# A decoder trunk's last pair of dilated heads: its merge, transposes and gate moved into the output stage

## The chip, the cores and the metric

One Trainium2 chip, one of its cores. The metric is the device time of one execution in microseconds (us); the number quoted for a kernel is the median of several runs.

## What is computed

One layer of a decoder trunk on 2,048 tokens of 1,024 features, all in float32. Cut to what matters:

```python
h = layer_norm(x, ln0_g, ln0_b)
proj = h @ w_in                      # 1024 -> qa, ka, va, qb, kb, vb (512 each), gate (1024)
ya = dilated_mixture(qa, ka, va, rel_bias)   # 8 heads of 64: for dilation 1, 4, 16 a banded softmax
                                             # attention with output o_c and log-denominator lse_c;
                                             # ya = sum_c softmax(lse)_c * o_c
yb = stick_breaking(qb, kb, vb)              # 8 heads of 64
y = concat([ya, yb], axis=-1) * silu(gate)   # 2048 x 1024
out = y @ w_out + b_out
return layer_norm(ALPHA * h + out, ln_g, ln_b)
```

## The kernel before

The kernel has four blocks, one after the other: front (first norm, projections), stick (stick-breaking heads), dilated (dilated heads) and output. A block of instructions is left by all engines together. Its products are exact to float32 by three passes: each operand is split into a high part (a copy rounded to the matrix format, mostly by ScalarE) and a low part (the difference, by VectorE), and high x high, high x low and low x high are summed in PSUM.

**Dilated block** (`dilated_phase`, from line 1141). Four pairs of heads; the two heads of a pair (`par` 0 and 1) share the 128 rows of one k-step of the later output product: pair p is k-step p, the stick heads are k-steps 4 to 7. One head has 20 bunches, for dilation 16, 4 and 1 in this order. For every bunch TensorE makes scores, VectorE their bias and maximum (L1499), ScalarE the exponentials (L1439), TensorE transposes them (L1384) and multiplies by the values (L1401, L1402), and VectorE writes the result into `rows` (L1517). GpSimd reorders q and k of the next head (casts, L681). As dilations 16 and 4 leave their results in another order of tokens, SP moves them: dilation 16 through memory in two steps (`move_second`, L1290 and L1295), dilation 4 by 16 small transfers (`move_first`, L1302), both into `moved`. Then the three results are weighed (`weigh_maxima`, `weigh_sums`, small operations of VectorE with one exponential of ScalarE) and merged: GpSimd makes three products and two sums into `y_pos` (L1617, L1619, L1621). For a finished pair, TensorE transposes `y_pos` in four chunks of 512 tokens (L1412), VectorE multiplies them by the gate (L1555), and SP stores them into `y_d` (L1268).

The order of the work is written out by hand, as a program for each engine, with semaphores between them. All pairs but the last do the weighing and the gating during the next pair. For the last head the weighing comes at the block's end (`LAST_WEIGH`), the merge is made by VectorE in four chunks (`merge_last`, L1567, L1570), each with its transposes, gate and store behind it, and SP ends the block with `finish(PAIRS - 1)`, which waits until the stores have landed.

**Output block** (`output_phase`, from line 1657). 16 token tiles of 128 tokens, 8 k-steps, two halves of 512 columns, three passes: 48 matmuls a tile (L1765), 768 in all. The first four tiles are worked k-step by k-step, as the parts of w_out (512 KB each) are loaded (L1715, four slots) and split (ScalarE L1785, VectorE L1816). From the fifth tile on, a tile takes its eight k-steps in one go. y is loaded tile by tile (L1704, four slots `SLOTS`), split by ScalarE (L1791, which from the fifth tile on waits for the products of the tile four before) and VectorE (L1811). For tile n VectorE adds the base (L1834: residual and bias, made from x by L1823 and L1826), takes the statistics (L1838, L1842), makes the base of tile n + 2, splits y of tile n + 4, and normalises tile n (L1851, L1854) with the reciprocal root from GpSimd (L1752, L1754). SP stores the tile (L1719).

Of the kernel before, what the change touches and what calls it, by code (L numbers as in the profile page):

```python
# [9 lines left out]
ALU = mybir.AluOpType  # L10
# [633 lines left out]
class HeadTiles:  # L644
# [18 lines left out]
    def add_others(self, nc, stack):  # L663
# [5 lines left out]
        self.q_hi_res = {1: m.sb("q_hi_res4", [P, T], F32R), 2: m.sb("q_hi_res16", [P, T], F32R)}  # L669
        self.q_lo_res = {1: m.sb("q_lo_res4", [P, T], F32R), 2: m.sb("q_lo_res16", [P, T], F32R)}  # L670
# [470 lines left out]
def dilated_phase(nc, heads, a_stored, all_stored, b_stored, all_y_stored, qk_hi_d, qk_lo_d, gate_d, va_d, toe_d, ident, y_d):  # L1141
# [53 lines left out]
    LAST_WEIGH = 4  # L1195
# [5 lines left out]
    with ExitStack() as stack:  # L1201
        m = Memory(nc, stack)
        heads.add_others(nc, stack)
        k_both, q_hi2, q_lo0, bias = heads.k_both, heads.q_hi2, heads.q_lo0, heads.bias
        v = [m.sb(f"va{c}", [P, TB, 2 * DH], F32R) for c in range(3)]
# [5 lines left out]
        rows = m.ring("rows", 2, [P, 3, NTILE, ROW])  # L1211
        moved = m.sb("moved", [P, 2, NTILE, ROW])
        neg_m = m.sb("neg_m", [P, NTILE])
        diff = m.sb("diff", [P, 3, NTILE])
        weight = m.sb("weight", [P, 3, NTILE])
        den = m.sb("den", [P, 3, NTILE])
        factor = m.sb("factor", [P, 3, NTILE])
        y_pos = m.sb("y_pos", [P, TB, P])
        term = m.sb("term", [P, TB, DH])
        gate = m.sb("gate_a", [P, T])  # L1220
# [6 lines left out]
        gate_loaded = m.sem("gate_a_loaded")  # L1227
# [4 lines left out]
        second_moved, rows_back = m.sem("second_moved"), m.sem("rows_back")  # L1232
# [5 lines left out]
        last_step, last_merged = m.sem("last_step"), m.sem("last_merged")  # L1238
# [5 lines left out]
        MOVES = 16 * (1 + P // 32 * DILATIONS[1])  # L1244
        block = stack.enter_context(nc.Block())

        def run_turns(eng, one_step):

            for s in range(STEPS):
                one_step(0, None, s)  # L1250
            with eng.Fori(1, PAIRS) as it:
                for s in range(STEPS):
                    one_step(it, it - 1, s)
            for s in range(STEPS, STEPS + max(LAG_O, LAST_WEIGH + 2)):
                one_step(PAIRS - 1, None, s)

        @block.sync
        def _(sp):
# [46 lines left out]
            def head(it, par, last=False):  # L1305
# [36 lines left out]
            finish(PAIRS - 1)  # L1342

        @block.tensor
        def _(pe):
# [59 lines left out]
            def transpose_pair(pair, last_pair=False):  # L1405
                pe.wait_ge(merged, 1 + at(pair, 2, 1 if last_pair else 2))
                for ch in range(NCH):
                    if last_pair:
                        pe.wait_ge(last_merged, ch + 1)
# [17 lines left out]
            transpose_pair(PAIRS - 1, last_pair=True)  # L1427

        @block.scalar
        def _(act):  # L1430
# [31 lines left out]
            def one_step(it, before, s):  # L1462
# [13 lines left out]
                if s == STEPS + LAST_WEIGH:  # L1476
                    exp_weights(it, 1)
# [4 lines left out]
        def _(dve):  # L1482
# [74 lines left out]
            def merge_last(ch):  # L1557

                tiles = slice(4 * ch, 4 * ch + 4)
                out, part = y_pos[:, tiles, DH:P], term[:, tiles, :]  # L1560
                if ch == 0:
                    dve.wait_ge(merged, 2 * PAIRS)
                    dve.wait_ge(weigh_done, 2 * PAIRS)
                for c in range(3):
                    src = rows[1][:, 0, tiles, 0:DH] if c == 0 else moved[:, c - 1, tiles, 0:DH]
                    share = factor[:, c, tiles].unsqueeze(2).broadcast_to([P, 4, DH])
                    dve.tensor_tensor(out if c == 0 else part, src, share, ALU.mult).then_inc(last_step, 1)  # L1567
                    if c > 0:
                        dve.wait_ge(last_step, 4 * ch + 2 * c)
                        last = dve.tensor_tensor(out, out, part, ALU.add)  # L1570
                        if c == 1:
                            last.then_inc(last_step, 1)
                            dve.wait_ge(last_step, 4 * ch + 3)
                        else:
                            last.then_inc(last_merged, 1)

            def one_step(it, before, s):
# [8 lines left out]
                for after, small_sums in ((0, weigh_maxima), (1, weigh_sums)):  # L1586
# [4 lines left out]
                    if s == STEPS + LAST_WEIGH + after:  # L1591
                        small_sums(it, 1)
# [5 lines left out]
            for ch in range(NCH):  # L1598
                merge_last(ch)
                if ch > 0:  # L1600
                    apply_gate(PAIRS - 1, ch - 1)
            apply_gate(PAIRS - 1, NCH - 1)

        @block.gpsimd
        def _(pool):
# [48 lines left out]
            merge(PAIRS - 1, 0)  # L1654


def output_phase(nc, x, mv_all, rstd_all, y_d, w_out, ln0_g, ln0_b, b_out, ln_g, ln_b, out):
# [5 lines left out]
    SLOTS = 4  # L1663
    HALVES = D // CH
    RAW = 4
    with ExitStack() as stack:  # L1666
        m = Memory(nc, stack)
        wo_raw = m.ring("wo_raw", RAW, [P, D])
        wo_hi = m.sb("wo_hi", [P, KD, D], F32R)
        wo_lo = m.sb("wo_lo", [P, KD, D], F32R)  # L1670
        y_sb = m.ring("y_sb", SLOTS, [P, KD, P])
        y_hi = m.ring("y_hi", SLOTS, [P, KD, P], F32R)
        y_lo = m.ring("y_lo", SLOTS, [P, KD, P], F32R)
        base = m.ring("base", SLOTS, [P, D])
        u = m.ring("u", 2, [P, D])
        res = m.ring("res", 2, [P, D])
        g_res, b_res = m.sb("g_res", [P, D]), m.sb("b_res", [P, D])
        b_out_row = m.sb("b_out_row", [P, D])
        g_row, b_row = m.sb("g_row", [P, D]), m.sb("b_row", [P, D])
# [4 lines left out]
        acc = m.banks("out_ps", SLOTS * HALVES)  # L1684
        wo_loaded = m.sems("wo_loaded", RAW)
        y_loaded, x_loaded = m.sems("y4_loaded", SLOTS), m.sems("x4_loaded", SLOTS)
        res_rows_loaded, out_rows_loaded = m.sem("res_rows_loaded"), m.sem("out_rows_loaded")
        rows_scaled, rows_ready, neg_half_set = m.sem("rows_scaled"), m.sem("rows_ready"), m.sem("neg_half4_set")
        wo_hi_done, wo_split = m.sem("wo_hi_done"), m.sem("wo_split")
# [8 lines left out]

        @block.sync
        def _(sp):  # L1700
            def load_y(n):
                if n >= SLOTS:
                    sp.wait_ge(y_split, n - SLOTS + 1)
                sp.dma_start(y_sb[n % SLOTS][:], y_d[:, n * P:(n + 1) * P].rearrange("(k p) t -> p k t", p=P)) \  # L1704
                    .then_inc(y_loaded[n % SLOTS], 16)

            def load_x(n):
                if n >= SLOTS:
                    sp.wait_ge(sum_done, HALVES * (n - SLOTS + 1))
                sp.dma_start(base[n % SLOTS][:], x[n * P:(n + 1) * P, :]).then_inc(x_loaded[n % SLOTS], 16)  # L1710

            def load_wo(k):
                if k >= RAW:
                    sp.wait_ge(wo_split, k - RAW + 1)
                sp.dma_start(wo_raw[k % RAW][:], w_out[k * P:(k + 1) * P, :]).then_inc(wo_loaded[k % RAW], 16)  # L1715

            def store(n):
                sp.wait_ge(res_done, n + 1)
                sp.dma_start(out[n * P:(n + 1) * P, :], res[n % 2][:]).then_inc(stored[n % 2], 16)  # L1719

            load_y(0)
            load_wo(0)
            load_y(1)
            load_wo(1)
            load_y(2)
            load_y(3)
            for k in range(2, KD):
                load_wo(k)
            for row, src in ((g_res, ln0_g), (b_res, ln0_b), (b_out_row, b_out)):
                sp.dma_start(row[:], src.partition_broadcast(P)).then_inc(res_rows_loaded, 16)  # L1730
            for n in range(SLOTS):
                load_x(n)
            for n in range(SLOTS, 2 * SLOTS):
                load_y(n)
            for row, src in ((g_row, ln_g), (b_row, ln_b)):
                sp.dma_start(row[:], src.partition_broadcast(P)).then_inc(out_rows_loaded, 16)
            for n in range(TB):
                if n + SLOTS < TB:
                    load_x(n + SLOTS)
                if n + 2 * SLOTS < TB:  # L1740
                    load_y(n + 2 * SLOTS)
# [5 lines left out]
        def _(pool):  # L1747
            pool.memset(neg_half[:], -0.5).then_inc(neg_half_set, 1)
            pool.wait_ge(neg_half_set, 1)
            for n in range(TB):  # L1750
# [6 lines left out]
        def _(pe):  # L1757
            def products(n, k):

                for half in range(HALVES):  # L1760
                    if k == 0 and n >= SLOTS:
                        pe.wait_ge(sum_done, HALVES * (n - SLOTS) + half + 1)
                    cols = slice(half * CH, (half + 1) * CH)
                    for a, (y, w) in enumerate(((y_hi, wo_hi), (y_hi, wo_lo), (y_lo, wo_hi))):
                        last = pe.matmul(acc[(n % SLOTS) * HALVES + half][:], y[n % SLOTS][:, k, :], w[:, k, cols],  # L1765
                                         start=(k, a) == (0, 0), stop=(k, a) == (KD - 1, 2))
                    if k == KD - 1:
                        last.then_inc(mm_done, 1)

            for k in range(KD):  # L1770
                pe.wait_ge(wo_split, k + 1)
# [175 lines left out]
```

## Time and profile before

| | us |
|---|---|
| median of 3 runs | 1766.65 |
| lowest, highest | 1762.42, 1768.78 |
| the profiled execution, its own time | 1758.86 |
| its span | 1757.0 |
| busy: TensorE / VectorE / ScalarE / GpSimd | 1650.7 / 1172.8 / 797.9 / 330.9 |

The profile is of one execution. Times are counted from the start of its span. PE is TensorE's matmul, DVE VectorE, ACT ScalarE, POOL GpSimd, SP the engine that issues the transfers; a q behind a name is that engine's sequencer. A busy share over the whole span says little of one stage; nearly all rows below are of the last 250 us, where the dilated block ends and the output block runs.

### The profile page before, as it was taken

To read this page: it belongs to the slowest core of one execution; us is meant where nothing else is said; L and a number is where in the kernel's file an instruction comes from. 1 tells how busy PE (TensorE), PEld (TensorE's weight loads), DVE (VectorE), ACT (ScalarE), POOL (GpSimd) and SP (SyncE) were. 2 spreads that over 40 slices of the span, in tenths; PEclk is the share of its full clock that TensorE was granted. 3 is DMA by queue.
4 is the path that set the end of the run, shared out by engine and by line. 5 is a ranking of instruction groups with operands and counts; after the bars stand their busy time and mean duration, and the time that the engine had idled before them with its cause. 6 is when DMAs were issued, how large, how long until landed. Compare 5 with 4: busy or idle time off the path is not lost. (4 is left out here: it accounts for less than half of the span.)

```text
span 1757.0 us, 27634 instructions
## 1 busy us (share of the span) xinstructions
PE 1650.7 (94%) x9138; PEld 1399.1 (80%) x9138; DVE 1172.8 (67%) x2323; ACT 797.9 (45%) x1993; POOL 330.9 (19%) x207
## 2 busy tenths in 40 slices
PE   5789999999979999999999999998999999949997
PEld 4577888888768888888878788887998998937886
DVE  5531124322326888888888888886887888865996
ACT  3341113211214555555555555555997888931000
POOL 2102100000000000000000000000576677501331
PEclk9899999999999999999999999998998999969999
DMA  4316966699739555755664575434677777456541
GB/s 170 142 58 214 332 240 222 209 274 293 254 147 264 164 179 182 249 157 170 196 213 156 157 201 165 154 108 132 197 212 206 229 230 204 127 168 212 180 144 60
DMA packets 222069, 332.48 MB, mean 189 GB/s; under 512 B 52269, under 2 KB 145896, under 8 KB 215596
## 3 DMA queue, kind: packets, MB, share of 16 engines
q1 hardware_dynamic: 217452, 321.35, 57.8%
q0 software_dynamic: 2400, 9.48, 1.7%
q8 instruction: 63, 1.03, 0.3%
q14 instruction: 74, 0.61, 0.1%
q10 hardware_dynamic: 2080, 0.01, 0.1%
HBM read 204.05 MB, written 122.39 MB: 186 GB/s over the span
## 5 line engine op out<-in xcount | busy, mean ns | idle before, releaser
L1049 ACT ACTIVATE WT_hi<-wt_ps 128x512 fp32r<-128x512 f32 (+1 forms) x320 | 171.1, 535 | 315.8 <-PE wt_ps L981 315.8
L1095 DVE TENSOR_TENSOR_SCAN W<-w,W,zeros 128x512 f32<-128x512 f32 x192 | 248.2, 1293 | 59.1 <-ACT w L1041 58.4
L379 PE MATMUL proj<-h_hi,w_hi 128*128 128x512 f32 x640 | 259.5, 405 | 19.8 <-DVE h_lo L555 16.0
L379 PE MATMUL proj<-h_hi,w_lo 128*128 128x512 f32 x640 | 252.4, 394 | 0.0
L379 PE MATMUL proj<-h_lo,w_hi 128*128 128x512 f32 x640 | 252.0, 394 | 0.0
L1103 DVE TENSOR_TENSOR WT_lo<-wt_ps,WT_hi 128x512 fp32r<-128x512 f32 (+1 forms) x320 | 187.3, 586 | 2.2 <-ACT WT_hi L1049 2.2
L1439 ACT ACTIVATE prob<-neg_s,rows 128x256 f32<-128x256 f32 (+1 forms) x384 | 173.5, 455 | 14.8 <-DVE rows L1499 13.2
L981 PE MATMUL wt_ps<-ident,W 128*128 128x128 f32 x1088 | 173.5, 275 | 6.7 <-DVE WT_lo L1103 5.9
L1041 ACT ACTIVATE w<-z_ps 128x512 f32<-128x512 f32 (+2 forms) x320 | 169.1, 528 | 20.5 <-PE z_ps L971 20.0
L981 PEld LDWEIGHTS wt_ps<-ident,W 128*128 128x128 f32 x1088 | 131.7, 140 | 43.3 <-DVE WT_lo L1103 15.5
L1401 PE MATMUL oa_ps<-va,PT_hi 128*128 128x128 f32 x600 | 150.4, 288 | 12.9 <-DVE rows L1517 12.7
L1017 PE MATMUL proj_a<-h_hi,wa_hi 128*128 128x512 f32 x384 | 152.7, 398 | 9.3 <-DMA wa_lo<-wa_d 9.2
L955 POOL TENSOR_TENSOR y_sum<-y_sum,gate 64x512 f32<-64x512 f32 x32 | 41.2, 1289 | 635.4 <-DVE y_sum L1110 635.4
L379 PEld LDWEIGHTS proj<-h_hi,w_hi 128*128 128x128 f32 x640 | 121.9, 190 | 47.5 <-DVE h_lo L555 17.9
L1017 PE MATMUL proj_a<-h_lo,wa_hi 128*128 128x512 f32 x384 | 153.2, 399 | 0.0
L1017 PE MATMUL proj_a<-h_hi,wa_lo 128*128 128x512 f32 x384 | 152.2, 396 | 0.0
L1499 DVE CUSTOM_DVE_ANT_0 neg_s<-s_ps,h_lo 128x256 f32<-128x256 f32 (+1 forms) x384 | 122.3, 362 | 41.3 <-PE s_ps L1376 37.9
L1095 DVE TENSOR_TENSOR_SCAN W<-w,ones_above 128x128 f32<-128x128 f32 (+3 forms) x128 | 114.2, 893 | 48.3 <-ACT w L1041 47.0
L1402 PE MATMUL oa_ps<-va,PT_lo 128*128 128x128 f32 x600 | 144.8, 278 | 0.0
L379 PEld LDWEIGHTS proj<-h_hi,w_lo 128*128 128x128 f32 x640 | 121.8, 190 | 26.7
L1000 PE MATMUL o_ps<-WT_hi,dv 128*128 128x512 f32 (+1 forms) x320 | 142.2, 444 | 0.0
L379 PEld LDWEIGHTS proj<-h_lo,w_hi 128*128 128x128 f32 x640 | 122.3, 191 | 23.3
(157 smaller groups left out, 3462.9 us busy)
## 6 DMA issues: line engine op xcount, KB each, us to landing
va_d<-st SPq DMA_DIRECT2D x96, 256.0 KB, 3.7
wa_hi<-wa_d SPq DMA_DIRECT2D x48, 512.0 KB, 3.8
wa_lo<-wa_d SPq DMA_DIRECT2D x48, 512.0 KB, 5.0
va<-va_d SPq DMA_DIRECT2D x24, 1024.0 KB, 8.1
wa_d<-x_sb SPq DMA_DIRECT2D x24, 512.0 KB, 3.8
w_raw<-in_w_tiles SPq DMA_DIRECT2D x18, 512.0 KB, 5.1
x_sb<-in_x SPq DMA_DIRECT2D x16, 512.0 KB, 5.8
qk_hi_d<-st SPq DMA_DIRECT2D x32, 256.0 KB, 2.8
```

Of the source, the lines that this page charges most:

```text
L379: last = pe.matmul(acc[n % ACC_SLOTS][:], w[w_slot(t)][:, k, :], h[ch][:, k, :], start=(k, a) == (0, 0), stop=(k, a) == (KD - 1, 2))
L981: last = pe.transpose(t_ps[n % T_SLOTS][:, i * P:(i + 1) * P], W[(QB * u + i) % W_SLOTS][:, j * P:(j + 1) * P], ident[:])
L1000: pe.matmul(o[:, cols], dv[h % 2][:, c * QB + j, :], WT_hi[n % PART_SLOTS][:, cols], start=False, stop=False)
L1017: last = pe.matmul(acc[a % 2][:], wt[a % 2][:, k, :], ht[ch % 2][:, k, :], start=rest == 0, stop=rest == KD * 3 - 1)
L1041: act.activation(w[n % W_IN][:, 0:width], z_ps[n % Z_SLOTS][:, 0:width], ACT.Sigmoid, scale=-SCALE).then_inc(w_done, 1)
L1049: act.activation(WT_hi[n % PART_SLOTS][:, cols], t_ps[n % T_SLOTS][:, cols], ACT.Copy) \
L1095: dve.tensor_tensor_scan(W[n % W_SLOTS][:, 0:width][:, ::-1], w[n % W_IN][:, 0:width][:, ::-1], above[:, ::-1], first, ALU.mult, ALU.max). ...
L1103: dve.tensor_tensor(WT_lo[n % PART_SLOTS][:, cols], t_ps[n % T_SLOTS][:, cols], WT_hi[n % PART_SLOTS][:, cols].bitcast(F32), ALU.subtract) ...
L1401: pe.matmul(out, PT_hi[b % PART_SLOTS][:, w], vk, start=(kb == 0), stop=False)
L1402: last = pe.matmul(out, PT_lo[b % PART_SLOTS][:, w], vk, start=False, stop=(kb == nk - 1))
L1439: last = act.activation(prob[b % SCORE_SLOTS][:, col:col + nk * P], neg_s[b % NEG_SLOTS][:, col:col + nk * P], ACT.Exp, scale=-1.0, bias=r ...
L1499: last = dve.tensor_tensor_reduce(out=neg_s[b % NEG_SLOTS][:, col:col + nk * P], in0=s_ps[b % 2][:, col:col + nk * P], in1=bias[par][:, c, ...
```

## The change

The dilated block ends with the last head's value products and moves. What followed there for the last pair goes into the output block:

- VectorE weighs the last head, GpSimd merges it in one piece of each of its five operations, TensorE transposes it in four chunks behind the k-steps at places 3 and 4 of the first pass, VectorE gates it, ScalarE and VectorE split it for all 2,048 tokens. It isn't stored to `y_d`; the output product reads the split tiles.
- The k-steps are taken in the order 4, 5, 6, 7, 0, 1, 2, 3, so that the last pair (k-step 3) comes last.
- During the last head, SP loads y of k-steps 4 to 7 for the first three tiles (384 tokens) and three parts of w_out (`load_ahead`, after `move_second`), and GpSimd splits that y and the first two parts (`split_ahead`, after its last merge, at the end of its program in the dilated block). The tiles lie in memory that the last head no longer uses.
- The first pass of the output block works three token tiles instead of four (two PSUM banks go to the transposes); w_out has three slots instead of four, x three instead of four, and y, from the fourth tile on, two instead of four. ScalarE's high part of y for tile n waits for the products of tile n - 2.
- VectorE's split of the fourth tile stands ahead of its first sum.

The core of the diff:

```diff
@@ dilated_phase, SP
                 move_second(it, par)
+                if last:
+                    tail.load_ahead(sp, w_out, y_d)
...
             head(PAIRS - 1, 1, last=True)
-            finish(PAIRS - 1)
@@ dilated_phase, PE, ACT, DVE
             run_turns(pe, one_step)
-            transpose_pair(PAIRS - 1, last_pair=True)
...
-                if s == STEPS + LAST_WEIGH:
-                    exp_weights(it, 1)
...
             run_turns(dve, one_step)
-            for ch in range(NCH):
-                merge_last(ch)
-                if ch > 0:
-                    apply_gate(PAIRS - 1, ch - 1)
-            apply_gate(PAIRS - 1, NCH - 1)
@@ dilated_phase, POOL
             merge(PAIRS - 1, 0)
+            pool.wait_ge(s_done, STEPS * (PAIRS - 1) + NB + 4)
+            tail.split_ahead(pool)
+class Tail:
+    K_ORDER = (4, 5, 6, 7, 0, 1, 2, 3)
+    FIRST, AHEAD, RAW = 3, 2, 3
+    K_AHEAD = 4
...
+    def load_ahead(self, sp, w_out, y_d):
+        k = self.K_ORDER[0]
+        sp.dma_start(self.y_raw.bitcast(F32), y_d[k * P:(k + self.K_AHEAD) * P, 0:self.FIRST * P]
+                     .rearrange("(k p) t -> p k t", p=P)).then_inc(self.y_loaded, 16)
+        for i in range(self.RAW):
+            self.load_wo(sp, i, w_out)
+    def split_ahead(self, pool):
+        pool.wait_ge(self.y_loaded, 16)
+        pool.tensor_copy(self.y_hi, self.y_raw.bitcast(F32)).then_inc(self.ahead_hi, 1)
+        pool.wait_ge(self.ahead_hi, 1)
+        pool.tensor_tensor(self.y_lo, self.y_raw.bitcast(F32), self.y_hi.bitcast(F32), ALU.subtract) \
+            .then_inc(self.ahead_done, 1)
+        for i in range(self.AHEAD):
+            pool.wait_ge(self.raw_loaded[i], 16)
+            pool.tensor_copy(self.wo_hi[i], self.wo_raw[i]).then_inc(self.ahead_hi, 1)
+            pool.wait_ge(self.ahead_hi, i + 2)
+            pool.tensor_tensor(self.wo_lo[i], self.wo_raw[i], self.wo_hi[i].bitcast(F32), ALU.subtract) \
+                .then_inc(self.ahead_done, 1)
@@ output_phase, SP
+            sp.dma_start(mid_raw[:], y_d[MIDDLE[0] * P:(MIDDLE[-1] + 1) * P, 0:FIRST * P]
+                         .rearrange("(k p) t -> p k t", p=P)).then_inc(mid_loaded, 16)
+            for i in range(RAW, KD):
+                if i - RAW < AHEAD:
+                    sp.wait_ge(tail.ahead_done, i - RAW + 2)
+                else:
+                    sp.wait_ge(wo_split, i - RAW - AHEAD + 1)
+                tail.load_wo(sp, i, w_out)
...
+            sp.wait_ge(merged, 1)
+            sp.dma_start(b_out_row, b_out.partition_broadcast(P)).then_inc(res_rows_loaded, 16)
@@ output_phase, POOL
+            pool.wait_ge(weigh_done, 1)
+            y_pos, term = tail.y_pos[:, :, DH:P], tail.term[:]
+            for c in range(3):
...
@@ output_phase, PE
+            for i, k in enumerate(K_ORDER):
+                if i < AHEAD:
+                    pe.wait_ge(tail.ahead_done, i + 2)
+                else:
+                    pe.wait_ge(wo_split, i - AHEAD + 1)
+                if k == MIDDLE[0]:
+                    pe.wait_ge(mid_split, 1)
+                if k == LAST_K:
+                    pe.wait_ge(y3_split, 1)
+                for n in range(FIRST):
+                    products(n, i)
+                for ch in TRANSPOSED.get(i, ()):
+                    transpose_last(ch)
+            for n in range(FIRST, TB):
+                pe.wait_ge(y_split, n - FIRST + 1)
+                pe.wait_ge(y3_split, n // QB + 1)
+                for i in range(KD):
+                    products(n, i)
@@ output_phase, ACT
             def high_y(n):
-                act.wait_ge(y_loaded[n % SLOTS], 16 * (n // SLOTS + 1))
-                if n >= SLOTS:
-                    act.wait_ge(mm_done, HALVES * (n - SLOTS + 1))
+                slot = n % Y_SLOTS
+                act.wait_ge(y_loaded[slot], 32 * ((n - FIRST) // Y_SLOTS + 1))
+                if n >= FIRST + Y_SLOTS:
+                    act.wait_ge(mm_done, HALVES * (n - Y_SLOTS + 1))
@@ output_phase, DVE
+            weigh_maxima()
+            split_wo(2)
+            weigh_sums()
+            split_wo(3)
...
+            split_wo(4)
+            split_wo(5)
+            split_wo(6)
+            gate_last(0)
+            gate_last(1)
+            split_wo(7)
+            split_last(0)
+            gate_last(2)
+            gate_last(3)
+            for ch in range(1, NCH):
+                split_last(ch)
...
             make_base(0)
             make_base(1)
+            split_y(FIRST)
             for n in range(TB):
                 add_base(n)
                 if n + 2 < TB:
                     make_base(n + 2)
-                if n + SLOTS < TB:
-                    split_y(n + SLOTS)
+                if n + FIRST + 1 < TB:
+                    split_y(n + FIRST + 1)
                 normalise(n)
```

## Rows read from the trace of the kernel before

**Rows 1.** Busy time of the engines by stretch, then granted clock, DMA share, GB/s:

```profile
core 0: us, PE busy (x) PEld busy (x) DVE busy (x) ACT busy (x) POOL busy (x), PEclk, DMA share, GB/s
1542.40:1549.30 6.90, 0.00 (x0) 0.00 (x0) 4.47 (x19) 0.52 (x2) 0.00 (x0) 0.76 0.08 15
1549.30:1558.50 9.20, 4.43 (x16) 2.86 (x16) 8.26 (x19) 0.00 (x0) 0.00 (x0) 0.50 0.20 76
1558.50:1568.80 10.30, 0.00 (x0) 0.00 (x0) 2.44 (x2) 2.32 (x3) 0.10 (x1) 0.50 0.74 244
1568.80:1573.30 4.50, 4.44 (x11) 3.47 (x12) 2.93 (x4) 2.97 (x3) 0.00 (x0) 0.50 1.14 324
```

**Rows 2.** Timeline of PE: start, length, engine and line, work, count, idle before:

```profile
1536.42 0.60 PE L1384 MATMUL pt_ps<-ident,prob 128*128 128x128 f32 x4
...
1541.99 0.27 PE L1402 MATMUL oa_ps<-va,PT_lo 128*128 128x128 f32 x1
...
1568.86 0.79 PE L1765 MATMUL out_ps<-wo_hi,y_hi 128*128 128x512 f32 x1 [11.12 <-DVE wo_lo L1816]
```

**Rows 3.** Timeline of SP, the issues of transfers, from 1526 us on:

```profile
1526.40 0.38 SPq L1295 DMA_DIRECT2D moved<-move_d  x1
1532.77 10.39 SPq L1302 DMA_DIRECT2D moved<-rows  x16
1551.91 6.92 SPq L1268 DMA_DIRECT2D y_d<-gate_a  x4
1561.02 0.39 SPq L1704 DMA_DIRECT2D y_sb<-y_d  x1
```

**Rows 4.** The chain of waits that ended last, start and length, from 1617 us on:

```profile
1617.26 130.20 PE out_ps L1765 x573
...
1747.54 1.30 DVE u L1834 x2
...
1752.59 1.28 DVE res L1854
```

**Rows 5.** Issues of transfers from 1500 to 1600 us: size, us to landing:

```profile
moved<-move_d SPq DMA_DIRECT2D x1, 528.0 KB, 4.2
```

**Rows 6.** Groups of POOL's instructions by form: busy us, mean ns, idle before:

```profile
L1621 POOL TENSOR_TENSOR y_pos<-y_pos,term 128x1024 f32<-128x1024 f32 x14 | 33.4, 2384 | 1.1
...
L681 POOL CAST q_hi_res<-q_hi 128x2048 fp32r<-128x2048 f32 x8 | 31.4, 3924 | 18.0 <-DMA q_lo<-qk_lo_d 18.0
...
L673 POOL MEMSET h_lo<- 64x2048 f32 x1 | 1.8, 1816 | 3.6 <-PE proj_a L1017 3.6
```

**Rows 7.** Timeline of POOL: the last merge by it, and two roots:

```profile
1515.62 1.91 POOL L1617 TENSOR_TENSOR y_pos<-rows,factor 128x1024 f32<-128x1024 f32 x1 [10.44 <-DVE factor L1547]
...
1523.92 2.39 POOL L1621 TENSOR_TENSOR y_pos<-y_pos,term 128x1024 f32<-128x1024 f32 x1
...
1622.44 1.14 POOL L1752 TENSOR_SCALAR rstd<-mv 128x1 f32<-128x1 f32 x1 [5.95 <-DVE mv L1842]
...
1739.49 0.22 POOL L1752 TENSOR_SCALAR rstd<-mv 128x1 f32<-128x1 f32 x1 [8.07 <-DVE mv L1842]
```

**Rows 8.** Timeline of DVE: weighing, one round with a split, one without:

```profile
1544.53 0.19 DVE L1532 TENSOR_TENSOR neg_m<-rows,moved 128x16 f32<-128x16 f32 x1 [1.39 <-DMA moved<-rows]
...
1547.10 0.42 DVE L1567 TENSOR_TENSOR y_pos<-rows,factor 128x256 f32<-128x256 f32 x1
...
1619.63 1.28 DVE L1834 TENSOR_TENSOR u<-out_ps,base 128x512 f32<-128x512 f32 x2
...
1624.74 1.22 DVE L1811 TENSOR_TENSOR y_lo<-y_sb,y_hi 128x1024 fp32r<-128x1024 f32 x1
...
1628.40 1.28 DVE L1834 TENSOR_TENSOR u<-out_ps,base 128x512 f32<-128x512 f32 x2
...
1715.97 1.28 DVE L1834 TENSOR_TENSOR u<-out_ps,base 128x512 f32<-128x512 f32 x2
...
1722.94 1.28 DVE L1854 SCALAR_TENSOR_TENSOR res<-res,rstd,b_row 128x1024 f32<-128x1024 f32 x1
```

**Rows 9.** Timeline of ACT: the high part of one tile of y:

```profile
1628.53 1.06 ACT L1791 ACTIVATE y_hi<-y_sb 128x1024 fp32r<-128x1024 f32 x1 [11.87 <-PE out_ps L1765]
```

More of the change, by code:

```diff
@@ L1210, in dilated_phase @@
         o_low = m.ring("oa_low", 2, [P, 4, DH])
[L1211 to L1220, printed above, removed]
+        va2, va0, va1 = (m.sb(f"va{c}", [P, TB, 2 * DH], F32R) for c in (2, 0, 1))
+        v = [va0, va1, va2]
+        rows, moved, gate, y_pos, term = tail.rows, tail.moved, tail.gate, tail.y_pos, tail.term
+        neg_m, diff, weight, den, factor = tail.neg_m, tail.diff, tail.weight, tail.den, tail.factor
         s_ps, t_ps = m.banks("s_ps", 2), m.banks("pt_ps", 2)
@@ L1666, in output_phase @@
+def output_phase(nc, tail, x, mv_all, rstd_all, y_d, w_out, ident, ln0_g, ln0_b, b_out, ln_g, ln_b, out):
+    FIRST, AHEAD, RAW, K_ORDER, K_AHEAD = tail.FIRST, tail.AHEAD, tail.RAW, tail.K_ORDER, tail.K_AHEAD
+    HALVES = D // CH
+    LAST_K = K_ORDER[-1]
+    LOADED = [k for k in range(KD) if k != LAST_K]
+    MIDDLE = K_ORDER[K_AHEAD:-1]
+    ORDINARY = KD - AHEAD
+    TRANSPOSED = {3: (0, 1), 4: (2, 3)}
+    Y_SLOTS = 2
     with ExitStack() as stack:
         m = Memory(nc, stack)
-        wo_raw = m.ring("wo_raw", RAW, [P, D])
@@ L1697, in output_phase, with wo, y_of @@
         block = stack.enter_context(nc.Block())
+        def wo(part, i):
+            if i < AHEAD:
+                return (tail.wo_hi, tail.wo_lo)[part][i]
+            return (wo_hi, wo_lo)[part][:, i - AHEAD, :]
+        def y_of(part, n, k):
+            if k == LAST_K:
+                return (y3_hi, y3_lo)[part][:, n * P:(n + 1) * P]
+            if n >= FIRST:
+                return (y_hi, y_lo)[part][n % Y_SLOTS][:, LOADED.index(k), :]
+            tile, first = ((mid_hi, mid_lo)[part], MIDDLE[0]) if k in MIDDLE else ((tail.y_hi, tail.y_lo)[part], K_ORDER[0])
+            return tile[:, k - first, n * P:(n + 1) * P]
         @block.sync
@@ L1757, in _, with products @@
         def _(pe):
-            def products(n, k):
+            def products(n, i):
+                k = K_ORDER[i]
                 for half in range(HALVES):
-                    if k == 0 and n >= SLOTS:
-                        pe.wait_ge(sum_done, HALVES * (n - SLOTS) + half + 1)
+                    if i == 0 and n >= FIRST:
+                        pe.wait_ge(sum_done, HALVES * (n - FIRST) + half + 1)
                     cols = slice(half * CH, (half + 1) * CH)
[L1764 to L1767, printed above, removed]
+                    for a, (y, w) in enumerate(((0, 0), (0, 1), (1, 0))):
+                        last = pe.matmul(acc[(n % FIRST) * HALVES + half][:], y_of(y, n, k), wo(w, i)[:, cols],
+                                         start=(i, a) == (0, 0), stop=(i, a) == (KD - 1, 2))
+                    if i == KD - 1:
```

314 lines of the change are left out of this document (182 added, 132 removed).

## The prediction

> **What bounds the kernel now.** I read the table of stretches first. From 1542.4 us on, PE has no matmul, then 16 short transposes, then nothing until 1568.8 [rows 1]; the gap lies ahead of the output stage. PE's timeline gives its edges: the last value product of the dilated stage ends at 1541.99 + 0.27 = 1542.26, the first output product starts at 1568.86 and was released by the split of w_out [rows 2]: 26.6 us. SP's timeline says why the gap is so long: the 16 issues of the first move end at 1543.16, the four stores of the last gated pair at 1558.83, and the output stage's first load leaves at 1561.02, when the last store has landed and every engine has passed the end of the block [rows 3]. Then w_out and y are loaded and split from nothing. The chain of waits shows that TensorE bounds the stage itself, 573 matmuls in an unbroken 130.20 us, and the end behind it: VectorE's sum, statistics and two normalising steps to 1752.59 + 1.28 = 1753.87, then the store to 1757.0 [rows 4]. One output matmul is 130.20 / 573 = 0.2272 us, a token tile of 48 is 10.9 us.
>
> **Part 1, the block boundary.** The last pair's weights, merge, transposes, gate and its four stores leave the dilated block. SP is then through at 1543.16 as before; its four new issues (y, three parts of w_out) stand between the second move at 1526.40 and the first move at 1532.77, in a wait of 6 us [rows 3]. VectorE, ScalarE and TensorE end by 1543.2. GpSimd is new at the end: after its merge it splits 384 tokens of y (1,536 elements a lane) and two parts of w_out (1,024 each). The block ends for all when GpSimd is done, so its time is the term to size.
> It starts when y has landed. The second move takes 4.2 us [rows 5], so it is in at 1530.6; 786 KB behind it, at the 324 GB/s of the stretch from 1568.8 [rows 1], take 2.4: 1533.0. Beside the move it would be 1531.0, the early end. The subtractions have two full inputs like the merge's addition, 2.384 us for 1,024 [rows 6]: 3.58 + 2 x 2.38 = 8.3. The casts are bounded above by the reordering cast, 3.92 for 2,048 [rows 6], 2.94 + 2 x 1.96 = 6.9, whose reads are strided, and below by the memset, 1.82 for 2,048 [rows 6], 1.36 + 2 x 0.91 = 3.2, which reads nothing. A contiguous cast lies between in just that respect; I take the middle, 5.1. With six gaps of 0.08 the sum is 13.9 (12.0 to 15.7). GpSimd is done at 1533.0 + 13.9 = 1546.9, so the output stage starts at **S = 1547.0** (1543.3, SP's end, to 1551). VectorE's work in this head has at most one operand in SBUF, and the merge ran beside it at 1.91 [rows 7]; I put no slowing on either.
>
> **Part 2, TensorE's first pass.** Two k-steps are ready at S; the first matmul starts at S + 0.3. PE has then been idle for nearly 5 us. After 1542.4 the mean clock fell to 0.76 in one stretch and stood at 0.50 until 1573.3 [rows 1]; I take the same 4.5 us at half clock, a loss of 2.25 (0 if the clock is still up). 768 matmuls x 0.2272 = 174.5. Sixteen transposes move into the pass; four of this shape take 0.60 at full clock [rows 2], so 2.4. Together 179.2.
> Can it be fed? One step is 18 matmuls, 4.1 us; four steps bring PE to S + 18.9. Parts 3 to 7 of w_out come at 512 KB per 1.6 us at 324 GB/s behind y's 590 KB, far sooner than every 4.1. The merge is closer. Weights and sums took 1544.53 to 1547.10, 2.6 us [rows 8]; with one 1.2 us split between they are done at S + 3.8, and the five merge operations ran 1515.62 to 1526.31, 10.7 us [rows 7]: S + 14.5, 4.4 us ahead of the transposes. Gate and split of the last pair follow beside steps 4 to 6. In that stretch VectorE makes five subtractions of 1.2 us with both operands in SBUF. GpSimd's one-column operation took 1.14 beside such instructions and 0.22 with VectorE idle [rows 7], so if each of the five gets in between, the merge ends at 14.5 + 6.1 = S + 20.6 and PE waits 1.7. I take 0.5 of 0 to 1.7.
> The Trainium skill, SBUF — State Buffer, section Who interferes with whom, says that a VectorE instruction with two SBUF inputs and a GpSimd instruction that reads SBUF exclude each other for their whole length. By that rule the 1.7 would be paid in full, and GpSimd's splits ahead, beside PSUM readers, would be untouched; the two one-column rows agree with it.
> Token tile 3 needs its y split, which VectorE now does before its first sum, and a free accumulator: by the same steps both are there at about S + 36, when PE ends the first pass at S + 37. Before, PE lost about 2 us here. So PE ends at 1547.0 + 0.3 + 179.2 + 0.5 = 1727.0 against 1747.5: **20.5 us earlier**.
>
> **Part 3, the tail.** y's ring shrinks from four slots to two. ScalarE's high part of tile n waits for the products of tile n - 2 (before: n - 4), and VectorE's split of tile m + 4 stands between the base of m + 2 and the normalisation of m. So VectorE can't do that until PE has ended tile m + 2, and runs two tiles behind. Its round is 1628.40 - 1619.63 = 8.77 us [rows 8], under PE's 10.9, so PE isn't held: the split is ready 1.06 [rows 9] + 1.22 after tile n - 2. But at the end the backlog counts. Call tile 13's end t13; PE's end E is t13 + 21.8. The split of 15 ends at t13 + 2.3; normalising 11 takes 2.5 (1624.74 + 1.22 to 1628.40 [rows 8]); rounds 12 and 13, without a split, 8.25 each (1715.97 to 1722.94 + 1.28 [rows 8]): t13 + 21.3. Rounds 14 and 15, without a base, 6.33 each (1747.54 to 1753.87 [rows 4]): E + 12.2. Before it was E + 6.4: **5.8 us given back**.
>
> **Sum.** -20.5 + 5.8 = -14.7 us on the span. On the profiled execution, 1758.86, that is 1744.2. It lies 7.8 below the median of the runs, 1766.65, of which I take the same 14.7: **1752 us**. Smaller loads of x, rows and y hide behind the first pass as before; the ring of three for x leaves a load some 12 us, and 512 KB come in 1.6 at the rate above; the waits that SP loses lie off the path.
>
> **Rivals.**
> (a) VectorE is not behind at the end. For it speaks that it caught up before, from four tiles to none, with 2.1 us spare per tile; against, that the wait for tile n - 2 stands in the code of each round. It gives 1766.65 - 20.5 = 1746.
> (b) Nothing is gained: the block isn't left before 1561, since GpSimd's splits start late or cost twice the bound. For it: GpSimd is the only engine whose new work no row shows. Against: it would need 28 us where the dearest rows give 15.7. Then PE's 20.5 shrinks by 14, the tail costs its 5.8: 1766, no change.
> (c) Slower: the ring of two makes PE and VectorE wait in turn. Place: tiles 5 to 15. If the split of tile n comes only after tile n - 1 has ended, PE waits 1.06 + 1.22 + 0.1 = 2.4 on each of 11 tiles, 26.4 us, and VectorE then has no backlog: -20.5 + 26.4 = +5.9, 1772.5. It decides from the point where VectorE's round exceeds PE's 10.9; the row says 8.77, so x would have to land some 12 us late too.
>
> **Chances.** Forecast 0.76, (a) 0.10, (b) 0.07, (c) 0.05, and 0.02 for anything else. About 0.3%, 5.3 us, is what a measurement of this kernel tells from no change. Forecast and (a) are faster, with a little of the forecast's tail within 0.3%: faster 0.87, same 0.08, slower 0.05. The early end takes S = 1543.3 and a clock still up, 3.7 + 2.2 less: 1746, and with part of (a) 1744; the late end S = 1551, the full 1.7, and transposes at half clock (2 more): 1759. I give **1744 to 1759**.
>
> **What would show it.** GpSimd's last split ends near 1547 and PE's first output product follows within 0.5 us; the 16 transposes stand between steps 3 and 5 without a wait over 2 us; PE then runs without gaps to near 1727; ScalarE's high part starts at each tile's end and VectorE's last normalisation ends 12 us after PE. I am wrong if PE's first product is later than 1552, if PE waits for y in tiles 5 to 15, or if the end follows PE by 6 us.

## The result and the profile after

The changed kernel takes 1744.77 us (median of 5 runs, 1741.01 to 1751.65), the kernel before 1763.37 in the same number of runs; the ratio is 0.9907, with a 95% interval of 0.988 to 0.9933. The profiled execution took 1741.01 us, its span is 1739.2.

The stretches of the kernel after, with the columns of [rows 1] (busy time of each engine, granted clock, DMA share, GB/s):

```profile
1541.00:1543.90 2.90, 0.00 (x0) 0.03 (x1) 0.43 (x2) 0.40 (x2) 2.51 (x3) 0.88 0.19 36
1543.90:1547.30 3.40, 3.40 (x8) 2.72 (x9) 2.96 (x13) 1.17 (x2) 0.06 (x1) 0.50 0.70 184
1547.30:1550.00 2.70, 2.70 (x7) 2.04 (x7) 0.13 (x1) 0.00 (x0) 2.42 (x2) 0.50 1.01 399
1550.00:1563.50 13.50, 13.50 (x60) 10.96 (x59) 12.05 (x5) 6.10 (x6) 10.92 (x4) 1.00 0.47 162
...
1724.40:1739.20 14.80, 0.15 (x1) 0.00 (x0) 9.57 (x13) 0.00 (x0) 1.58 (x4) 0.61 0.26 106
```

TensorE is without work for 2.9 us here, where [rows 1 and 2] had 26.6 with 16 transposes in them. Then it is busy to 1724.4, the first 6.1 us at half clock (granted clock 0.50, 1.2 of 2.4 GHz). The last row is the price: 14.8 us lie behind TensorE's end, and VectorE is busy for 9.57 of them.

TensorE's timeline after, answering to [rows 2]:

```profile
1540.69 0.27 PE L1395 MATMUL oa_ps<-va,PT_lo 128*128 128x128 f32 x1
...
1543.90 1.19 PE L1841 MATMUL out_ps<-h_hi,h_lo 128*128 128x512 f32 x2 [2.93 <-PEq L1200]
...
1563.41 1.04 PE L1851 MATMUL y_ps<-ident,y_pos 128*128 128x128 f32 x8
1568.42 1.03 PE L1851 MATMUL y_ps<-ident,y_pos 128*128 128x128 f32 x8
...
1724.16 0.39 PE L1841 MATMUL out_ps<-wo_hi,y_lo 128*128 128x512 f32 x1
```

The first output product was released by the block's end (L1200), neither by data nor by a split. The transposes have no wait before them.

GpSimd's timeline after, answering to [rows 6 and 7]: its splits ahead, then the last merge.

```profile
1531.67 1.47 POOL L1672 CAST h_lo<-q_hi_res 128x1536 fp32r<-128x1536 f32 x1 [6.64 <-PE s_ps L1369]
1533.22 3.48 POOL L1674 TENSOR_TENSOR q_lo_res<-q_hi_res,h_lo 128x1536 fp32r<-128x1536 f32 x1
1536.64 1.05 POOL L1678 CAST h_hi<-rows 128x1024 fp32r<-128x1024 f32 x1
...
1541.21 2.34 POOL L1680 TENSOR_TENSOR h_hi<-rows,h_hi 128x1024 fp32r<-128x1024 f32 x1
...
1547.58 1.91 POOL L1818 TENSOR_TENSOR y_pos<-rows,factor 128x1024 f32<-128x1024 f32 x1 [3.62 <-DVE factor L1935]
...
1551.44 3.39 POOL L1822 TENSOR_TENSOR y_pos<-y_pos,term 128x1024 f32<-128x1024 f32 x1
1554.90 2.91 POOL L1820 TENSOR_TENSOR term<-moved,factor 128x1024 f32<-128x1024 f32 x1
1557.89 3.26 POOL L1822 TENSOR_TENSOR y_pos<-y_pos,term 128x1024 f32<-128x1024 f32 x1
```

The splits end at 1543.55 and the output block begins 0.3 us later. A contiguous cast of 1,024 elements takes 1.05 us, half of what the strided one takes for as many (3.92 for 2,048, [rows 6]). The merge runs from 1547.58 to 1561.15, 13.6 us instead of 10.7 [rows 7]: its last three operations are longer by 0.9 to 1.0 each. What they shared their time with stands in VectorE's timeline after, which answers to [rows 8]:

```profile
1551.33 1.23 DVE L1940 TENSOR_TENSOR wo_lo<-rows,wo_hi 128x1024 fp32r<-128x1024 f32 x1 [3.90 <-ACT wo_hi L1877]
1552.47 3.57 DVE L2000 TENSOR_TENSOR h_lo<-y_mid,h_lo 128x1152 fp32r<-128x1152 f32 x1
1555.96 7.41 DVE L1940 TENSOR_TENSOR wo_lo<-rows,wo_hi 128x1024 fp32r<-128x1024 f32 x3
...
1692.69 1.09 DVE L1958 TENSOR_TENSOR y_lo<-y_sb,y_hi 128x896 fp32r<-128x896 f32 x1 [2.27 <-ACT y_hi L1889]
...
1703.67 1.09 DVE L1958 TENSOR_TENSOR y_lo<-y_sb,y_hi 128x896 fp32r<-128x896 f32 x1 [2.27 <-ACT y_hi L1889]
...
1734.81 1.28 DVE L1993 SCALAR_TENSOR_TENSOR moved<-moved,rstd,rows 128x1024 f32<-128x1024 f32 x1
```

Three splits of w_out took 7.41 us there, where one takes 1.23 by itself. In the steady state VectorE waits 2.27 us in every round for ScalarE's high part of y, 11 us apart, which is TensorE's pace. Its last operation ends at 1736.09, 11.7 us behind the end of TensorE's last product (1724.16 + 0.23); before it was 5.9 (1753.87 against 1747.73 + 0.23). TensorE's last product before:

```profile
1747.73 0.39 PE L1765 MATMUL out_ps<-wo_hi,y_lo 128*128 128x512 f32 x1
```

**The common zero.** Executions differ in when the last head ends: between 1538.3 and 1543.8 us in the ten profiled ones below, in no order. TensorE's work up to there is the same in all of them. So the table counts from the end V of the last value product of the dilated heads (start + 0.27). All but V are us after V, "PE's last" is the start of TensorE's last product, "DVE's end" the end of VectorE's last operation. The ratio is that of the run times to those of the kernel before on the same chip. One of the six runs of e2_part_inside, 1762.25 us, was a slow one and isn't in its ratio. All columns but the last are of one execution each.

| kernel | V | first output product | PE's last | DVE's end | end of span | ratio (95%) |
|---|---|---|---|---|---|---|
| before | 1542.26 | 26.6 | 205.5 | 211.6 | 214.7 | 1 |
| the change | 1540.96 | 2.9 | 183.2 | 195.1 | 198.2 | 0.9907 (0.988 to 0.9933) |
| e1_split_later | 1538.31 | 2.9 | 182.8 | 189.0 | 192.1 | 0.9869 (0.9846 to 0.9892) |
| e6_ring3 | 1540.63 | 2.7 | 182.0 | 188.2 | 191.3 | 0.9872 (0.985 to 0.9895) |
| e2_part_inside | 1539.96 | 1.7 | 184.9 | 196.9 | 199.9 | 0.9897 (0.9866 to 0.9928) |
| e3_both | 1539.95 | 1.6 | 184.8 | 191.0 | 194.1 | 0.9892 (0.9862 to 0.9923) |
| e4_no_split_ahead | 1543.52 | 6.0 | 186.0 | 197.9 | 201.0 | 0.9895 (0.9849 to 0.9942) |
| e5_no_load_ahead | 1539.52 | 11.7 | 191.3 | 203.3 | 206.4 | 0.995 (0.9923 to 0.9977) |
| e7_later_gates | 1543.23 | 1.7 | 184.5 | 190.7 | 193.8 | 0.9857 (0.9825 to 0.9889) |
| e8_switch | 1543.82 | 1.8 | 180.8 | 187.0 | 190.1 | 0.9866 (0.9843 to 0.9889) |

Counted so, the change is worth 214.7 - 198.2 = 16.5 us: 22.3 at TensorE's end, 5.8 of them given back behind it. The other 1.3 of the two spans' 17.8 lie ahead of V. Differences of 1 to 2 us in this table need care, as the clock alone can make them. Behind the same pause of 2.9 us TensorE worked 6.1 us at half clock in the change and 3.0 in e1_split_later, which loses 3.05 and 1.5 us. The stretches of e1_split_later, columns as above:

```profile
1541.24:1544.20 2.96, 2.96 (x7) 2.38 (x8) 2.58 (x11) 1.18 (x2) 0.07 (x1) 0.50 0.62 156
1544.20:1548.00 3.80, 3.80 (x18) 3.08 (x18) 0.51 (x3) 0.23 (x1) 3.07 (x2) 1.00 1.04 417
```

### The profile page after: what moved, and what is told of

It reads as the page before. It is cut to its first block and busy times, and to the rows that moved or that the text cites. A ratio compares the mean times of both kernels' runs of the same rounds, so it can differ in the third digit from the quotient of the medians.

```text
span 1739.2 us, 27630 instructions
## 1 busy us (share of the span) xinstructions
PE 1649.1 (95%) x9138; PEld 1399.1 (80%) x9138; DVE 1167.2 (67%) x2303; ACT 794.2 (46%) x1993; POOL 355.8 (20%) x218
## 5 line engine op out<-in xcount | busy, mean ns | idle before, releaser
L379 PE MATMUL proj<-h_hi,w_hi 128*128 128x512 f32 x640 | 259.6, 406 | 20.1 <-DVE h_lo L555 16.5
L1429 ACT ACTIVATE prob<-neg_s,rows 128x256 f32<-128x256 f32 (+1 forms) x384 | 173.5, 454 | 15.6 <-DVE rows L1487 13.9
```

Source lines behind the costliest of these rows:

```text
L379: last = pe.matmul(acc[n % ACC_SLOTS][:], w[w_slot(t)][:, k, :], h[ch][:, k, :], start=(k, a) == (0, 0), stop=(k, a) == (KD - 1, 2))
L1429: last = act.activation(prob[b % SCORE_SLOTS][:, col:col + nk * P], neg_s[b % NEG_SLOTS][:, col:col + nk * P], ACT.Exp, scale=-1.0, bias=r ...
```

## The experiments

**The tail, two ways.** First, VectorE's split of y was moved by one tile:

```diff
-                if n + FIRST + 1 < TB:
+                if n == 0:
                     split_y(n + FIRST + 1)
+                elif n > 1 and n + FIRST < TB:
+                    split_y(n + FIRST)
```

> The changed kernel with VectorE's split of y moved by one tile: from round 2 on, round n splits tile n + 3 instead of n + 4. Theory A (the tail was lengthened because the split in round n waits for the products of tile n + 2, so VectorE ran two tiles behind): TensorE's end stays near 1724.4, VectorE's last normalisation follows it by 6.4 us instead of 11.7, the span falls from 1739.2 by about 5.4 to 1734. Theory B (VectorE is behind because the accumulators and x have only three slots): the split's place doesn't matter, VectorE still ends 12 us after TensorE, span 1739. Theory C (the split one tile later starves TensorE of y): TensorE waits up to 2.1 us in each of tiles 5 to 15 and the span grows by up to 20.

Second, the split's place stayed and the two parts of y got a third slot (the loaded y keeps two):

```diff
-    Y_SLOTS = 2
+    Y_SLOTS, PARTS = 2, 3
...
-                if n >= FIRST + Y_SLOTS:
-                    act.wait_ge(mm_done, HALVES * (n - Y_SLOTS + 1))
+                if n >= FIRST + PARTS:
+                    act.wait_ge(mm_done, HALVES * (n - PARTS + 1))
```

> The changed kernel with three slots instead of two for the split parts of y (the loaded y keeps two), the split's place unchanged. Theory A: ScalarE now waits for the products of tile n - 3 instead of n - 2, VectorE runs one tile behind and catches up: the end follows TensorE's by 6.4 us, span about 1734, like the run that moves the split. Theory B (three accumulators and three slots of x make the lag): no change, 12 us and 1739.

VectorE's timeline at the end of the run with the split one tile later, then TensorE's last product in it, then the last product and VectorE's last operation in the run with three slots:

```profile
1717.37 1.28 DVE L1993 SCALAR_TENSOR_TENSOR moved<-moved,rstd,rows 128x1024 f32<-128x1024 f32 x1
1720.94 1.30 DVE L1973 TENSOR_TENSOR y_pos<-out_ps,rows 128x512 f32<-128x512 f32 x2 [2.29 <-PE out_ps L1841]
...
1726.00 1.28 DVE L1993 SCALAR_TENSOR_TENSOR moved<-moved,rstd,rows 128x1024 f32<-128x1024 f32 x1
```

```profile
1721.12 0.39 PE L1841 MATMUL out_ps<-wo_hi,y_lo 128*128 128x512 f32 x1
```

```profile
1722.66 0.39 PE L1841 MATMUL out_ps<-wo_hi,y_lo 128*128 128x512 f32 x1
1727.52 1.28 DVE L1993 SCALAR_TENSOR_TENSOR moved<-moved,rstd,rows 128x1024 f32<-128x1024 f32 x1
```

VectorE now waits 2.29 us for TensorE's last tile: it has caught up. It ends 5.9 us behind TensorE's last product (1727.28 against 1721.12 + 0.23), and 5.9 in the run with three slots too (1728.80 against 1722.66 + 0.23), where the change has 11.7. Accumulators and the slots of x were left alone in both, so theory B falls. In the first run no matmul waited for y (the loading of y as TensorE's weights did twice, 1.0 us at most; the only wait of a matmul behind the first was 0.56 us, for a sum), so C falls as well. The wait for tile n - 2, together with the place of the split in the round, made the tail: take away either, and 5.8 us of it are gone. Counted from V the spans are shorter by 6.1 and 6.9 us; the part above 5.8 is TensorE's earlier end, with 3 us at half clock in both runs against 6.1 in the change. The run times agree (0.9869 and 0.9872 against 0.9907), though the intervals overlap that of the change.

**The block's end.** GpSimd's split of the second part of w_out was moved across the boundary, first alone, then together with the split one tile later:

```diff
 # Tail.split_ahead, end of the dilated block
-        for i in range(self.AHEAD):
+        self.split_parts(pool, range(1))
...
 # output block, GpSimd
             pool.wait_ge(neg_half_set, 1)
+            tail.split_parts(pool, range(1, AHEAD))
             pool.wait_ge(weigh_done, 1)
```

> The changed kernel with GpSimd's split of the second part of w_out moved from the end of the dilated block to the start of the output block. Theory A (the block is left when its last engine is through, and that is GpSimd): the block now ends with SP's last issue, near 1542.1, and the first output product starts there, 1.8 us earlier; if the clock is then still up, another 3 us come on top, and TensorE would reach the transposes near 1558.5, 2.7 us ahead of a merge that still ends near 1561.2, so that 2 us of the gain are left; if the clock falls all the same, 1.8 us. Span 1737 in both cases, not below 1734. Rival (TensorE's start hangs on the loaded and split operands alone, not on the block's end): the first product starts no earlier than before, or step 2 waits for the second part, span 1739 or more.

> Both edits together: VectorE's split of y one tile later, and the second part of w_out split inside the output block. If the two act at different ends, they add: 5.4 + 2 us, span about 1732. If TensorE's earlier start only makes VectorE's backlog longer, no more than the 5.4 of the first edit.

TensorE's timeline of the run with the second part inside alone, below it VectorE's at the start of the weighing, and GpSimd's with its split of the second part and the first and last operation of the merge:

```profile
1541.66 0.70 PE L1846 MATMUL out_ps<-h_hi,h_lo 128*128 128x512 f32 x2 [1.69 <-PEq L1200]
...
1562.47 1.77 PE L1856 MATMUL y_ps<-ident,y_pos 128*128 128x128 f32 x8 [2.40 <-POOL y_pos L1827]
1569.15 1.03 PE L1856 MATMUL y_ps<-ident,y_pos 128*128 128x128 f32 x8
```

```profile
1542.35 0.52 DVE L1920 TENSOR_TENSOR neg_m<-rows,moved 128x16 f32<-128x16 f32 x1 [1.50 <-DMA moved<-rows]
1542.90 0.19 DVE L1922 TENSOR_TENSOR neg_m<-neg_m,moved 128x16 f32<-128x16 f32 x1
1543.12 2.25 DVE L1925 TENSOR_TENSOR diff<-neg_m,rows 128x16 f32<-128x16 f32 x1
```

```profile
1542.91 2.42 POOL L1684 TENSOR_TENSOR h_hi<-rows,h_hi 128x1024 fp32r<-128x1024 f32 x1
1548.03 1.91 POOL L1823 TENSOR_TENSOR y_pos<-rows,factor 128x1024 f32<-128x1024 f32 x1 [2.70 <-DVE factor L1940]
...
1559.21 3.21 POOL L1827 TENSOR_TENSOR y_pos<-y_pos,term 128x1024 f32<-128x1024 f32 x1
```

Theory A was right about the boundary: the first product comes 1.7 us after V instead of 2.9. It was wrong about what follows. I expected 2 us of gain and got a loss of 1.7 (199.9 against 198.2 after V), which the run times don't tell from no difference (0.9897, 0.9866 to 0.9928, against 0.9907). TensorE waited 2.40 us for the merge, and the granted clocks (columns of [rows 1]) show what that cost:

```profile
1541.60:1543.00 1.40, 1.34 (x4) 1.10 (x5) 0.62 (x2) 1.06 (x1) 1.24 (x3) 0.73 0.80 61
1543.00:1545.00 2.00, 2.00 (x6) 1.61 (x5) 1.97 (x2) 0.00 (x0) 2.00 (x1) 0.50 0.70 250
...
1562.00:1563.00 1.00, 0.53 (x4) 0.53 (x5) 1.00 (x1) 0.00 (x0) 0.41 (x1) 0.86 0.54 217
1563.00:1566.00 3.00, 3.00 (x11) 2.61 (x10) 2.91 (x4) 1.26 (x2) 0.00 (x0) 0.50 0.76 221
```

The clock fell shortly after the start, and again when TensorE had stood still for 2.40 us. The merge itself ended later, seen from V, than in the change (22.5 against 20.2 us): it began 1.5 us later and took 14.4 us instead of 13.6. One cause of the later start is in VectorE's rows: a subtraction of 16 elements, 0.19 us as a rule, took 2.25, as long as GpSimd's split of the second part ran beside it; the other is the move's transfers, for which VectorE's weighing waited 1.50 us in this earlier block. With the tail mended as well the two edits did not add: 194.1 after V is worse than 192.1 for the first alone, with the same wait of 2.41 us for the merge.

**What carries the gain at the start.** Two runs take the preparation away, one step after the other. In the first, ScalarE and VectorE do GpSimd's splits at the start of the output block; in the second the four loads ahead move there too:

```diff
 # dilated block
-            tail.split_ahead(pool)
 # output block, ScalarE; VectorE subtracts after each
+            act.activation(tail.y_hi, tail.y_raw.bitcast(F32), ACT.Copy).then_inc(tail.ahead_hi, 1)
+            for i in range(AHEAD):
+                act.activation(tail.wo_hi[i], tail.wo_raw[i], ACT.Copy).then_inc(tail.ahead_hi, 1)
 # second run only, SP
-                if last:
-                    tail.load_ahead(sp, w_out, y_d)
+            tail.load_ahead(sp, w_out, y_d)
```

> The changed kernel without GpSimd's splits during the last head: the loads ahead stay, and ScalarE and VectorE split y and the first two parts of w_out at the start of the output block. Theory A (most of the gain is the stage order: no store and no merge between the blocks, and operands already loaded; the split ahead only hides its own few steps): the block ends with SP, near 1.2 us after the last value product instead of 2.9; y's and w_out's parts take 1.5 + 1.75 + 1.2 us through ScalarE and VectorE; the first product starts some 2.7 us later than in the changed kernel, seen from the last value product, and the span is about 1742. Rival (the split by GpSimd is the main part, as its 11.9 us of work come off the path): 10 us or more are lost, span 1750.

> As the run without the split ahead, and the loads ahead too are moved to the start of the output block: of the change only the last pair's merge inside the output block, the order of the k-steps and the smaller rings are left. Theory A: y's first 786 KB land some 4.5 us after the block's start, the first product starts 7 to 8 us later than in the changed kernel, span about 1747: loading ahead is worth 5 us, the pair's move the remaining 15 of the 23 by which TensorE's end came forward. Rival (the loads ahead carry the gain, since a cold start from loads is what the old gap mostly was): 15 us or more lost, span 1754 and no better than before but for noise.

TensorE's first output product in these runs, the first and then the second:

```profile
1549.55 1.22 PE L1839 MATMUL out_ps<-h_hi,h_lo 128*128 128x512 f32 x2 [6.03 <-DVE h_hi L2003]
```

```profile
1551.19 1.22 PE L1838 MATMUL out_ps<-h_hi,h_lo 128*128 128x512 f32 x2 [11.66 <-DVE h_hi L2002]
```

Without the splits ahead the end of the span comes 2.8 us later after V (201.0), without the loads too another 5.4 (206.4). Both rivals fall, as 10 and 15 us would have been lost by them; the first products came 3.1 and 8.7 us later than in the change, a little more than expected. The run times show the second loss (0.995 against 0.9907, the intervals just overlap) and not the first (0.9895). What is left without either, 214.7 - 206.4 = 8.3 us, is as much as the two preparations together, and the tail's 5.8 are paid in it already: the pair's way into the output stage, the order of the k-steps and the smaller rings bring 205.5 - 191.3 = 14.2 us at TensorE's end. No run takes these three apart.

**The earlier start put to use.** On top of the two edits of e3_both the transposes were moved one k-step later, behind places 4 and 5, with the second half of the gates and splits in VectorE's round 0 (on ScalarE the high parts of that half move too):

```diff
-    TRANSPOSED = {3: (0, 1), 4: (2, 3)}
+    TRANSPOSED = {4: (0, 1), 5: (2, 3)}
...
                 add_base(n)
+                if n == 0:
+                    gate_last(2)
+                    gate_last(3)
+                    for ch in range(1, NCH):
+                        split_last(ch)
```

> Both edits (split of y one tile later, second part of w_out split inside the output block), and the last pair's transposes one k-step later, behind the places 4 and 5, with the second half of its gates and splits in VectorE's round 0. Theory A (in the run with both edits TensorE's earlier start was eaten by its 2.4 us wait for GpSimd's merge and the slow clock behind that wait): the wait is gone, from the last value product to TensorE's end takes 180 us instead of 185, VectorE ends 6 us behind, the span is about 1729 at an equal start of the last head. Rival (the merge isn't what holds it; VectorE is late for token tile 3 instead): TensorE waits 2 us or more at the end of the first pass and the span stays at 1732 to 1734.

TensorE's wait in this run:

```profile
1605.56 0.73 PE L1846 MATMUL out_ps<-h_hi,y_hi 128*128 128x512 f32 x2 [2.00 <-DVE y_lo L1966]
```

The wait for the merge was gone, but TensorE's last product came 184.5 us after V and not 180: a new wait of 2.0 us, for the split of token tile 5, which the late gates had pushed back, and a mean clock of 0.83 in the ten microseconds from 1600. So the theory was right about the merge, and its rival about VectorE being next, though at tile 5 and not at tile 3. The last run mends that order (its edit against this run):

```diff
+                if n > 3 and n + FIRST < TB:
+                    split_y(n + FIRST)
                 if n + 2 < TB:
                     make_base(n + 2)
-                if n == 0:
-                    split_y(FIRST + 1)
-                elif n > 1 and n + FIRST < TB:
-                    split_y(n + FIRST)
+                if n < 3:
+                    split_y(n + FIRST + 1)
```

> The run with the later gates, with VectorE's order of splits changed so that token tile 5 is not late: rounds 0 to 2 split tile n + 4 as in the changed kernel, round 3 none, later rounds tile n + 3 ahead of the base. Theory A (there, TensorE's one wait of 2 us near 1603 and the slow clock behind it came from the split of tile 5, which the 3.2 us of late gates had pushed back; the start itself had gained): no wait over 0.5 us in TensorE from its first output product on; from the last value product to its last one 181 us instead of 184.5, to the end of the span 190.5 instead of 193.8, against 192.1 for the first edit alone. Rival (the earlier start of TensorE is always eaten by whatever comes next on VectorE): another wait takes its place, 193 us or more.

TensorE's timeline of this run:

```profile
1545.59 0.94 PE L1846 MATMUL out_ps<-h_hi,h_lo 128*128 128x512 f32 x2 [1.76 <-PEq L1200]
...
1567.94 1.04 PE L1856 MATMUL y_ps<-ident,y_pos 128*128 128x128 f32 x8
1572.96 1.03 PE L1856 MATMUL y_ps<-ident,y_pos 128*128 128x128 f32 x8
...
1724.57 0.39 PE L1846 MATMUL out_ps<-wo_hi,y_lo 128*128 128x512 f32 x1
```

In TensorE's timeline no wait on another engine follows the first product. Its last one starts 180.8 us after V and the span ends at 190.1, as theory A had it. The run took 1735.06 us (median of 6, before 1760.26; 0.9866, 0.9843 to 0.9889). That beats the kernel before clearly, and the change by 8 us counted from V, though the two ratios' intervals overlap a little. The run times separate it neither from the simple mending of the tail nor from the run with the later gates, whose ratio is the lowest of all (0.9857). The 2 us against the mended tail are seen in one trace of each; the clock isn't their cause, as in both TensorE worked about 3 us at half clock at the start and then at full.

## Why the prediction was right

The time lies in the range, 0.8 us above its lower end, and the mechanism held: the start came forward, the tail gave some back. Point by point:

- **The block boundary.** The block ends with GpSimd, as argued; its last split ends 0.3 us before the output block starts, in the change, and moving one split away moved the start. The first output product was forecast at 1547.0 + 0.3, which is 1546.0 with V 1.3 us earlier; it came at 1543.90, 2.1 us sooner. The start of the chain was right: y's split began at 1531.67, or 1533.0 on the clock of before. The mis-sized term is the cast. I took the middle between the strided cast and the memset; contiguous casts took 1.47 and 1.05, close to the memset's bound (1.36 and 0.91). That is 1.5 of the 2.0 us by which the chain was shorter, 11.9 us instead of 13.9; the gaps, put at 0.5 in all, were nearly nothing. The subtractions were right (3.48 and 2.3 to 2.4 against 3.58 and 2.38).
- **The first pass.** From the first product to the end of the last I had 179.2 + 0.5 = 179.7 us; it was 1724.39 - 1543.90 = 180.5. The half clock lasted 6.1 us, not 4.5, a loss of 3.05 instead of 2.25. Its length is luck of the execution: the 3.0 us of e1_split_later, behind the same pause, cost 1.5. The 16 transposes took 2 x 0.87 by the chain of waits instead of 2.4, and the merge cost nothing instead of 0.5. The 768 matmuls are left with 175.7 instead of 174.5. (I divided by the 573 matmuls recorded; 12 tiles have 576, which would have made it 173.6.) Why they took that much more is open.
- **The merge's slack.** Uncontended I had 4.4 us, and a miss of 1.7 if every subtraction got in between. It was 2.3 (1561.15 against 1563.41): GpSimd lost 2.9 us, not 6.1. In the rows the two engines take turns: GpSimd's sum from 1551.44 ends at 1554.83, 2.3 us behind the end of VectorE's split at 1552.56, and VectorE's next split, from 1552.47 on, ends at 1556.04, 1.2 us behind that sum. So each of GpSimd's last three operations let one subtraction in, three in all and not five. VectorE lost more, 3.7 on the three splits alone (7.41 - 3 x 1.23), which I had not priced and which nobody waited for. The exclusion that the Trainium skill states (SBUF — State Buffer, Who interferes with whom) agrees with these rows and with the 2.25 us of the small subtraction; the splits ahead, beside VectorE's instructions that read PSUM, kept their 2.3 to 2.4 us, which also agrees. The wait of 1.7 us that I drew from it was not paid, since three subtractions got in and the merge had room for them.
- **The tail.** 5.8 us given back, as predicted; VectorE's end followed TensorE's by 11.7 us, with 12.2 forecast (there TensorE's end was taken 0.5 us early, before and after: 1747.46 by the chain of waits, 1747.96 by its last product). Either of two edits took the 5.8 away.
- **The rivals.** (a) fell with the tail's 11.7 us. (b) fell: the first product came at 1543.9. (c) fell: VectorE idled 2.27 us in its rounds while TensorE ran through.
- **The sum.** -14.7 was forecast and -16.5 measured after V. The difference of 1.8 is the start, 2.1 sooner, less the first pass, 0.8 longer, and the 0.5 by which TensorE's end before was taken too early. The point of 1752 stood on a median of 1766.65, and the kernel before has 1763.37 over five runs; that is 3.3 of the 7.2 us by which the point is too high. The 1.8 make another part, and the rest, 2.1, the traces don't explain.

V differs by 5.5 us between executions, and by up to 3.9 among kernels whose work ahead of V is the same. It goes with the time that TensorE is busy ahead of V on the same 8,354 recorded matmuls: 1466 to 1469 us in the seven executions with V before 1542.3, 1472 to 1474 in the three with V after 1543. What lengthens these matmuls in some executions is not settled.

## What to carry over

A gap between two stages shrinks when the work that stands in it is given a place elsewhere. About half of the gain, 8.3 of 16.5 us, came without any preparation: what the last stage delivers last is used last, and the next stage begins on results that were ready long ago. How much of this the order of the k-steps brought by itself no run shows. Loading and splitting ahead then add a few us each. When a ring shrinks to make room, look at which tile its slot waits for and at what stands behind that wait on the waiting engine: here it let TensorE run freely all the way and showed only at the end. And a start that is brought forward needs slack in what comes next: 1.2 us earlier, it made the merge end 2.3 us later, TensorE waited for it, and the end came no sooner; in two pairs of traces it came 1.7 and 2.0 us later.

## What was not expected

- TensorE's clock fell after short pauses: in e2_part_inside, with 1.7 us of idle time before the start, it was at half clock from 1543 to 1545, and after 2.40 us of waiting it was at half clock from 1563 to 1566. A wait of 2.4 us in the middle of a pass cost its length there and half of the 3 us behind it. How long the clock stayed low didn't follow from the pause: behind 2.9 us of idle time it was 6.1 us in one execution and 3.0 in another.
- An operation of 16 elements on VectorE, 0.19 us by itself, took 2.25 us beside GpSimd's split.
- Runs of one kernel spread by 8 us and more (before, 17 runs: 1754.3 to 1772.0), more than most edits here are worth. Counting from the last event of TensorE that no edit touches made differences of 2 to 3 us readable that the run times don't show, as far as single executions go.
